# Sparse attention with the values as weights and the probabilities weighted ahead of them

## The chip, the cores and the metric

The kernel runs on one core of a Trainium2 chip. The metric is the device time of one execution in microseconds; lower is better. Three runs of the kernel before took 1941.85, 1943.86 and 1944.75 us, a median of 1943.86.

## The reference

The kernel computes two blocks of two transformer layers each for one sequence of 512 tokens of width 1024. The change touches one part, the sparse attention of the second layer: 16 heads of 64 columns in 4 groups that share keys and values. Three branches (compressed keys, selected keys, a window) are weighted by gates and added. With 512 tokens the selected branch takes all 8 blocks and the window is 512 wide, so both are causal attention over all keys, with keys and values of their own.

```python
def nsa_attention(h, w_in, w_out, rel_bias, k_cmp, v_cmp, k_slc, v_slc, k_win, v_win):
    proj = h @ w_in
    q = proj[..., :H * d].reshape(B, T, G, R, d)
    gates = jax.nn.sigmoid(proj[..., H * d:]).reshape(B, T, G, R, 3)
    ...
        p_c = jax.nn.softmax(jnp.where(valid_c, s_c, NEG), axis=-1) * valid_c
        o_c = jnp.einsum('bgrqn,bgnd->bqgrd', p_c, v_cmp)
        ...
        p_s = jax.nn.softmax(s_s, axis=-1)
        o_s = jnp.einsum('bgrqk,bgqkd->bqgrd', p_s, vs)
        ...
        o_w = jnp.einsum('bgrqk,bgkd->bqgrd', p_w, vw)
        o = gi[..., 0:1] * o_c + gi[..., 1:2] * o_s + gi[..., 2:3] * o_w
    ...
    return o @ w_out
```

## The kernel before

The program is one hand-ordered list of instructions for each engine, tied by semaphores. PE is TensorE, DVE VectorE, ACT ScalarE; SP issues the loads, POOL is not used. Large products are "tiles" of 512 output columns, numbered in the order of the program (`tile_mm`, line 462): a tile takes two halves of weights of 1 MB, each loaded by SP into `raw`, rounded into `wH` by ACT (`hi`) and split into a rest `wL` by DVE (`lo`), and each product is three matmuls (`three`, lines 439 to 441). PSUM has 8 banks; even tiles write banks 0 to 3, odd ones 4 to 7. Tiles 27 and 28 make the queries, tile 29 and 30 are the output product of the attention (weights b_out).

The sparse attention stands between tile 28 and tile 29 (`nsa_pe`, `nsa_dve`, `nsa_act`, lines 1863 to 2162). Queries are cut in blocks i = 0 to 3 of 128; block i sees (i + 1) x 128 keys. For each i, group g of four heads r, and branch b (selected, window) there are heads (b, r). A unit is what fills one PSUM bank: one head for i = 3 (four key blocks) or i = 2 (three), two heads for i = 1, four for i = 0; 32, 32, 16 and 8 units, 88 in all, in the order of `GROUPS`. For each unit u:

- PE, `scores`: two matmuls for each head (`ksH`, `ksL`, lines 1875 and 1877) into bank u % 2.
- DVE, `bias_max` (line 1994): scales, adds the bias, writes `sB` in SBUF and leaves the maximum in `nm`.
- ACT, `exps` (line 2120): exponential from `sB` into `pB`, without a sum.
- PE, `turn` (line 1889): a transpose for each 128x128 block into a bank, and ACT, `copy_out` (line 2127), takes it into `ptB`.
- PE, `values` (line 1919): for each head and key block the transposed probabilities are the weights and the values the moving operand, 64 columns and a column of ones that gives the sum of the exponentials. fp32 takes two passes, each an instruction with its own weight load.

For each group and branch DVE (`out_unit`, lines 2008 to 2030) takes the reciprocal of that sum, multiplies it by the gate, scales the result by it and adds it into `oB`; the compressed branch (line 1906) is a third summand. After the four groups of a query block its `oB` is transposed by PE (line 1959), rounded into `hH` by ACT (line 2141) and split into `hL` by DVE (line 2074): the `tail`. The compressed branch has its own small chain four times (`c_scores`, `c_mask`, `c_exp`, `c_norm`, `c_turn`, `c_copy`, through tile `sc`). Ahead of the stage and at its end PE runs matmuls that nobody reads (`fill_halves`, `fill_rounded`, `fill`).

Of the kernel before, what the change touches and what calls it, by code (L numbers as in the profile page):

```python
# [186 lines left out]
def place(nc, ctx):  # L187
# [81 lines left out]
    t("vB", [P, NT, 2 * GRP, HD + 1], "misc")  # L269
# [21 lines left out]
    t("oB", [P, 2, GRP, 4 * HD], "ada")  # L291
    t("ptB", [P, 2, T], "ada", 8 * K)
    t("sc", [P, 2, HEADS, 32], "ada", 12 * K)
    t("sB", [P, 2, T], "scr")
    t("pB", [P, 2, T], "scr", 4 * K)
    s("cx", [P, 4, 16])
    s("wr", [P, 4, 4])
    t("ot", [P, 4 * HD], "misc", 14720)
# [54 lines left out]
def program(nc, d, out):  # L353

    ctx = ExitStack()
    with ctx:
# [105 lines left out]
        def tile_mm(pe, a, n0, tok=False, hbase=None, between=None, halves=(0, 1), at=0):  # L462
# [31 lines left out]
            for j in halves:  # L494
                pe.wait_ge(w_lo, n0 + j + 1)
                if j == 1 and a in DONE0:
                    for m in range(4):
                        for kk in range(4):
                            last = block(j, kk, m)
                        if m < 3:  # L500
                            last.then_inc(m_done, 1)

                    last.then_inc(half_used, 1)
                    continue
# [3 lines left out]
                for kk in range(1 if ahead else early if j == 0 else 0, 4):  # L508
                    if hbase is not None:
                        pe.wait_ge(h_lo, min(hbase + 4 * j + kk + 1, KC * 9) if a == 63 else hbase + 4 * j + kk + 1)  # L510
                    for m in range(4):
                        if (a, j, kk, m) == (29, 0, 0, 3):

                            pe.wait_ge(y_lo, 8 + 8)
                        last = block(j, kk, m)
                    if between and j == 1 and kk == at:
                        between()
# [3 lines left out]
        DONE0 = {7: 0, 30: 15, 51: 30, 52: 33, 53: 36, 54: 39, 56: 42, 60: 45, 66: 48, 68: 51, 72: 54}  # L521
        MLP_DONE0 = (3, 18)
# [68 lines left out]

        def fill_rounded(pe, b):

            for _ in range(4):
                pe.matmul(bank[0:HD, b, :], hH[:, 0, 0:HD], hL[:, 0, :], start=True, stop=True)
            for _ in range(4):
                pe.matmul(bank[0:32, b, :], hH[:, 0, 0:32], hL[:, 0, :], start=True, stop=True)
# [1178 lines left out]
        UNITS, FIRST, LAST = [], {}, {}  # L1776
        for i, g in GROUPS:
            if i == 0:
                split = [[(b, r) for b in range(2) for r in (e, e + 2)] for e in range(2)]
            elif i == 1:  # L1780
                split = [[(b, e), (b, e + 2)] for b in range(2) for e in range(2)]
            else:
                split = [[(b, r)] for b in range(2) for r in range(4)]
            FIRST[i, g] = len(UNITS)
            UNITS += [(i, g, (i + 1) * P, heads) for heads in split]
            LAST[i] = len(UNITS) - 1
        UN = len(UNITS)
        SCORED = [sum(len(x[3]) for x in UNITS[:u + 1]) for u in range(UN)]
        OF_BRANCH = {(x[0], x[1], b): u for u, x in enumerate(UNITS) for b, r in x[3]}

        BEGIN = [1, FIRST[0, 0] - 6, FIRST[2, 0] - 6, FIRST[1, 0] - 6]
        TURN = [LAST[3] + 7, LAST[0] + 7, LAST[2] + 5, LAST[1] + 5]


        n_mm, n_max, n_exp, n_t, n_pt, n_pv = (sem(n) for n in ("n_mm", "n_max", "n_exp", "n_t", "n_pt", "n_pv"))
        n_w, n_o, n_sum = sem("n_w"), sem("n_o"), sem("n_sum")


        x_mm, x_s, x_sub, x_exp, x_sum, x_w, x_t, x_pt = (sem(n) for n in (
            "x_mm", "x_s", "x_sub", "x_exp", "x_sum", "x_w", "x_t", "x_pt"))  # L1800
        sB, pB, ptB, oB, cx, wr, cmask = (sb[n] for n in ("sB", "pB", "ptB", "oB", "cx", "wr", "cmask"))


# [6 lines left out]
        def parts(u):  # L1810


            i, g, w, heads = UNITS[u]
            n0 = SCORED[u] - len(heads)
            return [(n0 + q, slice(q * w, (q + 1) * w), (((i * GRP + g) * 2 + b) * 4 + r) % 64, b, r)
                    for q, (b, r) in enumerate(heads)]

        def o_unit(i, g, b):

            return GROUPS.index((i, g)) * 3 + (b if (i, g) != GROUPS[0] else (b - 1) % 3)  # L1820
# [8 lines left out]
        def q_hi_act(act, a, mid):  # L1829
            for m in range(4):  # L1830
# [31 lines left out]

        def nsa_pe(pe):
            def scores(u):
                i, g, w, heads = UNITS[u]
                if u >= 2:
                    pe.wait_ge(n_max, SCORED[u - 2])
                else:

                    pe.wait_ge(acc_free[0], 4 * 14 + u + 1)  # L1870

                pe.wait_ge(ks_lo, 1 if g == 0 and all(b == 0 for b, r in heads) else g + 2)
                for n, part, c, b, r in parts(u):
                    more = min(part.stop + P, T) if i == 0 else part.stop
                    pe.matmul(bank[:, u % 2, part.start:more], q_stack(4 * g + r, i),  # L1875
                              ksH[:, b, g, 0:more - part.start], start=True, stop=False)
                    last = pe.matmul(bank[:, u % 2, part], q_stack(4 * g + r, i), ksL[:, b, g, 0:w],  # L1877
                                     start=False, stop=True)
                last.then_inc(n_mm, 1)

            def turn(u):
                pe.wait_ge(n_exp, SCORED[u])
                if u < 2:

                    pe.wait_ge(acc_free[0], 4 * 14 + 2 + u + 1)
                if u >= 2:
                    pe.wait_ge(n_pt, u - 1)
                for j in range(len(UNITS[u][3]) * UNITS[u][2] // P):
                    last = pe.transpose(bank[:, 2 + u % 2, j * P:(j + 1) * P], pB[:, u % 2, j * P:(j + 1) * P],  # L1889
# [3 lines left out]
            opened = [0]  # L1893

            def o_bank(ou):
                if ou >= 2 and ou == opened[0]:
                    pe.wait_ge(n_o, ou - 1)
                opened[0] = max(opened[0], ou + 1)
                return bank[:, 4 + ou % 2, :]

            def compressed(i, g):
                k = ORDER.index(i)
                if g == 0:
                    pe.wait_ge(x_pt, k + 1)
                    pe.wait_ge(vb_ev, 4)
                pe.matmul(o_bank(o_unit(i, g, 0))[:, 0:256], comp_flat(k)[:, g * P:(g + 1) * P], sb["vblk"][:, g, :],
                          start=True, stop=True).then_inc(n_pv, 1)

            def values(u):


                i, g, w, heads = UNITS[u]
                if u == FIRST[i, g] and u > 0:
                    compressed(i, g)
                pe.wait_ge(n_pt, u + 1)
                for q, (n, part, c, b, r) in enumerate(parts(u)):
                    o = o_bank(o_unit(i, g, b + 1))
                    for j in range(i + 1):
                        last = pe.matmul(o[:, r * (HD + 1):(r + 1) * (HD + 1)],  # L1919
                                         ptB[:, u % 2, part.start + j * P:part.start + (j + 1) * P],  # L1920
                                         vB[:, j, b * GRP + g, :], start=j == 0, stop=j == i)
                    if OF_BRANCH[i, g, b] == u and (q + 1 == len(heads) or heads[q + 1][0] != b):
                        last.then_inc(n_pv, 1)
                if u == OF_BRANCH[GROUPS[0] + (1,)]:
                    compressed(i, g)

            def c_scores(k, heads=range(HEADS)):
                i = ORDER[k]
                if k > 0:
                    pe.wait_ge(x_pt, k)  # L1930
                if k == 3:

                    pe.wait_ge(y_lo, 8 + 4)
                for hd in heads:
                    g = hd // 4

                    last = pe.matmul(bank[:, 6 + hd % 2, (hd // 2) * 64:(hd // 2 + 1) * 64]
# [5 lines left out]
            def c_turn(k):  # L1943
                pe.wait_ge(x_w, 3 * (k + 1))
                for g in range(GRP):
                    last = pe.transpose(bank[:, 6, g * P:(g + 1) * P], comp_flat(k)[:, g * P:(g + 1) * P], ident[:, :])
                last.then_inc(x_t, 1)

            def tail(k):
                if k == 3:  # L1950
                    fill(pe, bank[:, 0, :], 4)
                pe.wait_ge(n_o, 3 * GROUPS.index((ORDER[k], 3)) + 3)

                pe.wait_ge(x_pt, 3 if k < 2 else 4)
                if k >= 1:
                    pe.wait_ge(y_lo, 8 + 2 * k)
                for r in range(2):
                    for h in range(4):
                        last = pe.transpose(bank[:, 6 + r, h * P:(h + 1) * P],
                                            oB[:, k % 2, 2 * r + h // 2, (h % 2) * P:(h % 2 + 1) * P], ident[:, :])  # L1960
                    last.then_inc(y_t, 1)


            for u in range(-2, UN + 5):
# [1702 lines left out]
```

## Time and profile before

| | |
|---|---|
| median of three runs | 1943.86 us |
| the profiled execution | 1944.34 us |
| its span, first to last instruction | 1942.5 us |
| busy in the span: PE, weight loads, DVE, ACT | 1901.9, 1575.5, 1170.3, 867.5 us |
| mean granted clock of TensorE | 0.998 |
| sparse attention, end of tile 28 to start of tile 29 | 752.3 to 941.45 us |

The profile is one execution of the program. Busy times overlap between engines. PE's matmul durations are modelled from start to drain and overlap, so the distance of two starts says what one costs. The granted clock is a share of full speed; TensorE's levels are 1.2 and 2.4 GHz.

### The profile page before, as it was taken

Reading aid. Unit: us, or ns where it says so; the run is one execution under the profiler, and the core shown is the slowest. Engines: PE = TensorE matmul, PEld = TensorE weight load, DVE = VectorE, ACT = ScalarE, POOL = GpSimd, SP = SyncE. Lnnn points to the kernel's source line nnn. Section 1 sums busy time; section 2 is a strip of 40 time slices with the busy share of each in tenths; the row PEclk is TensorE's granted clock in tenths of the full one; section 3 lists DMA queues with packets and bytes.
Section 4 is the critical chain, followed back from the end, with each engine's and each line's share of the span. In section 5 each row is a group of like instructions: output and inputs, shape, how many; then the busy total and the mean of one; then the engine's idle time right before and its main releaser. Section 6 shows DMA issues by size and latency. Waiting matters only on the chain.

```text
span 1942.5 us, 24621 instructions
## 1 busy us (share of the span) xinstructions
PE 1901.9 (98%) x9386; PEld 1575.5 (81%) x9387; DVE 1170.3 (60%) x2080; ACT 867.5 (45%) x1407; POOL 0.2 (0%) x4
## 2 busy tenths in 40 slices
PE   7999999999999999999999999999999999999999
PEld 6777788888888887889888888888878888787887
DVE  7677786556657486666553343346743554867464
ACT  4347543222233574657442223135344434668453
POOL 0000000000000000000000000000000000000000
PEclk9999999999999999999999999999999999999999
DMA  9841354555553340000222222322221231242021
GB/s 366 306 171 44 129 191 180 205 184 195 193 189 135 108 152 22 1 1 2 88 93 93 94 101 88 106 86 87 99 75 66 87 136 65 87 137 80 1 98 65
DMA packets 42569, 223.86 MB, mean 115 GB/s; under 512 B 4540, under 2 KB 5308, under 8 KB 23918
## 3 DMA queue, kind: packets, MB, share of 16 engines
q1 hardware_dynamic: 42098, 222.37, 31.6%
q8 instruction: 56, 0.92, 0.2%
q10 hardware_dynamic: 380, 0.28, 0.1%
q14 instruction: 35, 0.29, 0.0%
HBM read 219.45 MB, written 3.19 MB: 115 GB/s over the span
## 4 chain that ended last, share of the span: by engine, by line
PE 87%; DVE 6%; ACT 3%; DMA 3%; issue 1%; SPq 0%; DVEq 0%; ACTq 0%
PE bank L439 24%; PE bank L441 24%; PE bank L440 24%; PE bank L1919 3%; DMA raw<-wts_d 2%; PE bank L1889 1%; PE bank L3228 1%; PE bank L1875 1%; PE bank L907 1%; PE bank L2540 1%; PE bank L1877 1%; PE bank L927 1%; ACT wH L411 1%; DVE wL L416 1%; DVE tmp L653 1%
## 5 line engine op out<-in xcount | busy, mean ns | idle before, releaser
L439 PE MATMUL bank<-hH,wH 128*128 128x512 f32 x1208 | 472.9, 391 | 1.9 <-DVE wL L416 1.3
L441 PE MATMUL bank<-hH,wL 128*128 128x512 f32 x1208 | 470.2, 389 | 0.0
L440 PE MATMUL bank<-hL,wH 128*128 128x512 f32 x1208 | 470.1, 389 | 0.0
L1192 ACT ACTIVATE wH<-raw 128x2048 fp32r<-128x2048 f32 x64 | 122.7, 1917 | 463.6 <-PE bank L441 463.6
L1237 DVE TENSOR_TENSOR wL<-raw,wH 128x2048 fp32r<-128x2048 f32 x64 | 146.6, 2291 | 268.9 <-ACT wH L1192 268.9
L439 PEld LDWEIGHTS bank<-hH,wH 128*128 128x128 f32 x1208 | 226.8, 188 | 50.8 <-ACT qT L1459 1.7
L441 PEld LDWEIGHTS bank<-hH,wL 128*128 128x128 f32 x1208 | 226.7, 188 | 47.4
L440 PEld LDWEIGHTS bank<-hL,wH 128*128 128x128 f32 x1208 | 226.8, 188 | 47.2 <-issue 0.5
L416 DVE TENSOR_TENSOR wL<-raw,wH 128x2048 fp32r<-128x2048 f32 x71 | 162.6, 2290 | 133.0 <-ACT wH L411 132.7
L411 ACT ACTIVATE wH<-raw 128x2048 fp32r<-128x2048 f32 x76 | 145.4, 1913 | 162.1 <-PE bank L441 120.2
L441 PE MATMUL bank<-aH,wL 128*128 128x512 f32 x512 | 199.2, 389 | 0.0
L439 PE MATMUL bank<-aH,wH 128*128 128x512 f32 x512 | 199.2, 389 | 0.0
L440 PE MATMUL bank<-aL,wH 128*128 128x512 f32 x512 | 199.2, 389 | 0.0
L439 PE MATMUL bank<-wH,hH 128*128 128x512 f32 x300 | 124.0, 413 | 1.0 <-DVE vA L1027 0.5
L441 PE MATMUL bank<-wH,hL 128*128 128x512 f32 x300 | 118.0, 393 | 0.0
L440 PE MATMUL bank<-wL,hH 128*128 128x512 f32 x300 | 117.7, 392 | 0.0
L440 PEld LDWEIGHTS bank<-aL,wH 128*128 128x128 f32 x512 | 96.1, 188 | 20.1
L441 PEld LDWEIGHTS bank<-aH,wL 128*128 128x128 f32 x512 | 96.1, 188 | 19.9
L439 PEld LDWEIGHTS bank<-aH,wH 128*128 128x128 f32 x512 | 96.1, 188 | 19.9
L780 DVE SCALAR_TENSOR_TENSOR x<-bank,mods,x 128x512 f32<-128x512 f32 (+1 forms) x83 | 57.0, 727 | 65.7 <-PE bank L441 65.4
L1919 PEld LDWEIGHTS bank<-vB,ptB 128*128 128x128 f32 x640 | 82.9, 193 | 13.9 <-ACT ptB L2127 6.5
L786 DVE CUSTOM_DVE_ANT_0 adab<-adab,cb 128x1024 f32<-128x1024 f32 x72 | 85.0, 1221 | 14.5 <-DMA adab<-ada_d 14.4
(422 smaller groups left out, 2748.8 us busy)
## 6 DMA issues: line engine op xcount, KB each, us to landing
raw<-wts_d SPq DMA_DIRECT2D x140, 1024.0 KB, 4.9
adab<-ada_d SPq DMA_DIRECT2D x72, 512.0 KB, 5.8
adac<-ada_d SPq DMA_DIRECT2D x24, 512.0 KB, 6.3
adaP<-ada_d SPq DMA_DIRECT2D x3, 2048.0 KB, 26.6
bt<-bias_rows SPq DMA_DIRECT2D x4, 1024.0 KB, 10.1
x<-x_d SPq DMA_DIRECT2D x2, 1024.0 KB, 8.6
adaP<-ada_d SPq DMA_DIRECT2D x2, 1024.0 KB, 13.0
peF<-ple_d SPq DMA_DIRECT2D x2, 1024.0 KB, 5.9
```

The source lines that it names most:

```text
L411: act.activation(wH[:, n % 2, :], raw[:, n % 2, :], ACT.Copy).then_inc(w_hi, 1)
L416: dve.tensor_tensor(wL[:, n % 2, :], raw[:, n % 2, :], wH[:, n % 2, :].bitcast(F32), ALU.subtract).then_inc(w_lo, 1)
L439: pe.matmul(o, l[0], r[0], start=start, stop=False)
L440: pe.matmul(o, l[0], r[1], start=False, stop=False)
L441: return pe.matmul(o, l[1], r[0], start=False, stop=stop)
L653: dve.scalar_tensor_tensor(out=tmp[:, nth(p, c) % 3, part], in0=x[:, c, part], scalar=scale(c), in1=rstd[:, part], op0=ALU.mult, op1=ALU.m ...
L780: dve.scalar_tensor_tensor(out=x[:, c0 + m, part], in0=o[:, part], scalar=gate(c0 + m), in1=x[:, c0 + m, part], op0=ALU.mult, op1=ALU.add) ...
L786: return dve.tensor_tensor_reduce(slot, slot, sb["cb"][:, :], 1.0, 0.0, ALU.mult, ALU.add, dst)
L907: pe.matmul(bank[:, u % 2, 0:w], qT[m * HD:(m + 1) * HD, h, i * P:(i + 1) * P], kT[m * HD:(m + 1) * HD, h, 0:w], start=True, stop=True).th ...
L1192: act.activation(wH[:, n % 2, :], raw[:, n % 2, :], ACT.Copy).then_inc(w_hi, 1)
L1237: dve.tensor_tensor(wL[:, n % 2, :], raw[:, n % 2, :], wH[:, n % 2, :].bitcast(F32), ALU.subtract).then_inc(w_lo, 1)
L1919: last = pe.matmul(o[:, r * (HD + 1):(r + 1) * (HD + 1)], ptB[:, u % 2, part.start + j * P:part.start + (j + 1) * P], vB[:, j, b * GRP + g ...
```

## The change

The units stay, but the four units of one (i, g, b) (for i = 1 of one (i, g), for i = 0 two) form a set, and what is summed is turned round: DVE divides by the sum and multiplies by the gate in SBUF, ahead of the transpose; the values are the weights (64 columns) and two heads' transposed probabilities move side by side (256 columns), head pair e in partitions 64 e to 64 e + 63; all three branches and key blocks accumulate in one PSUM bank for each (i, g), already in the layout of `hH` and `hL`. So the ones column, `out_unit`, `oB` and the transposes of the tail go. The sums of the exponentials come from ACT's accumulator. Transposed probabilities of i = 0 and 1 are copied by DVE instead of ACT. `pB` gets four slots, `ptB` several buffers, one in the second half of `raw`, so that SP loads the second half of b_out after the last use of it (`RAW_FREE`). Tile 28's second half runs output block by output block, with the gates' transposes and the first scores between; the last set's values and compressed branch stand inside tile 29, which no longer waits for all of the output at once. `vblk` is cleared by POOL. The fillers around the stage go. Later waits on `y_lo` and `y_hi` count 8 more, since the rests are 16 now.

```diff
-    t("vB", [P, NT, 2 * GRP, HD + 1], "misc")
+    t("vB", [P, NT, 2 * GRP, HD], "misc")
...
                 if j == 1 and a in DONE0:
+                    if between:
+                        for m in range(4):
+                            block(j, 0, m)
+                        between()
                     for m in range(4):
-                        for kk in range(4):
+                        for kk in range(1 if between else 0, 4):
                             last = block(j, kk, m)
                         if m < 3:
                             last.then_inc(m_done, 1)
+                            if after:
+                                after(m)
...
+                    if a == 29:
+                        pe.wait_ge(y_lo, Y0 + A_DONE[(4 * j + kk) // 2])
...
+        BEGIN = [4, 15, FIRST[2] - 2, FIRST[1] - 6]
+        AT = {x: max(LAST[x] + 2, BEGIN[ORDER.index(x[0])] + 11) for x in GROUPS}
...
+        def n_scores(pe, u):
+            i, g, w, heads = UNITS[u]
+            if u >= 2:
+                pe.wait_ge(n_max, SCORED[u - 2])
...
+            for r, part, b in todo:
+                pe.matmul(o[:, part], q_stack(4 * g + r, i), ksH[:, b, g, 0:w], start=True, stop=False)
+                last = pe.matmul(o[:, part], q_stack(4 * g + r, i), ksL[:, b, g, 0:w], start=False, stop=True)
+        def n_values(pe, s):
...
+            copied(pe, u0 + size - 1)
+            pt = ptB[PT[s]]
+            for b in (n,) if i >= 2 else range(2):
+                for j in range(i + 1):
+                    for e in range(2):
+                        if i >= 2:
+                            p = pt[:, e:e + 3:2, j * P:(j + 1) * P]
...
+                        last = pe.matmul(acc(x)[e * HD:(e + 1) * HD, :].rearrange("p (r q) -> p r q", r=2),
+                                         vB[:, j, b * GRP + g, :], p,
+                                         start=first and j == 0 and b == 0, stop=False, skip_group_check=True)
+        def n_compressed(pe, x):
...
+            for e in range(2):
+                last = pe.matmul(acc(x)[:, e * P:(e + 1) * P], sb["vblk"][:, g, e * P:(e + 1) * P],
+                                 comp_flat(ORDER.index(i))[:, g * P:(g + 1) * P], start=False, stop=True,
+                                 skip_group_check=True)
...
+            n_scores(pe, 2)
+            n_scores(pe, 3)
+            for t in range(UN):
+                turn(t)
+                if t + 4 < UN:
+                    n_scores(pe, t + 4)
+                for s, (i, g, n, u0, size) in enumerate(SETS):
+                    if u0 + size + 1 == t:
+                        n_values(pe, s)
+                for x in GROUPS:
+                    if AT[x] == t:
+                        n_compressed(pe, x)
+                for k in range(NT):
+                    if t == BEGIN[k]:
                         c_scores(k)
+                    if t == BEGIN[k] + 9:
+                        c_turn(k)
...
+            def over(u):
+                dve.wait_ge(n_exp, SCORED[u])
+                c, n = parts(u)[0][2], len(UNITS[u][3])
+                dve.reciprocal(rs[:, c:c + n], rs[:, c:c + n]).then_inc(n_den, 1)
+                dve.wait_ge(n_den, u + 1)
+                i, g, w, heads = UNITS[u]
+                for n, part, c, b, r in parts(u):
+                    last = dve.tensor_scalar(pB[:, u % 4, part], pB[:, u % 4, part], rs[:, c:c + 1],
+                                             gate[:, i, 4 * g + r, 1 + b:2 + b], ALU.mult, ALU.mult)
+                last.then_inc(n_sc, 1)
+            def copy_out(u):
+                dve.wait_ge(n_t, u + 1)
+                slot_wait(dve, u)
+                w = len(UNITS[u][3]) * UNITS[u][2]
+                dve.tensor_copy(slot(u), bank[:, TB[u % 2], 0:w]).then_inc(n_pt[1], 1)
...
+            bias_max(0)
+            gates()
+            q_lo_dve(dve, 28, [0])
+            over(0)
+            bias_max(1)
+            q_lo_dve(dve, 28, [1])
+            ks_dve(dve, 1)
+            bias_max(2)
+            for t in range(UN + 4):
+                if 0 <= t + 1 < UN:
+                    over(t + 1)
+                if t + 3 < UN:
+                    bias_max(t + 3)
...
+                for x in GROUPS:
+                    if t == AT[x] + 2:
+                        out_lo(x)
+                if t < UN and by_dve(t):
+                    copy_out(t)
...
+                if t in (UN - 3, UN - 2):
+                    dve.wait_ge(n_mm, UN)
+                    lo_part(dve, HALF0["b_out"], t - (UN - 3))
...
-                    act.activation(pB[:, u % 2, part], sB[:, u % 2, part], ACT.Exp, bias=nm[:, c:c + 1],
-                                   scale=-1.0).then_inc(n_exp, 1)
+                    act.activation(pB[:, u % 4, part], pB[:, u % 4, part], ACT.Exp, bias=nm[:, c:c + 1], scale=-1.0,
+                                   accum_out=rs[:, c:c + 1]).then_inc(n_exp, 1)
...
+            for t in range(UN + 4):
...
+                if t + 2 < UN:
+                    exps(t + 2)
+                if t < UN and not by_dve(t):
+                    copy_out(t)
...
+                if n == HALF0["b_out"] + 1:
+                    sp.wait_ge(n_pv, RAW_FREE)
...
-            pe.wait_ge(kc_ev, 1)
-            fill_halves(pe, 4)
-            fill_rounded(pe, 4)
-            pe.wait_ge(vb_set, 2)
+            tile_mm(pe, 28, N_B1, between=gate_rows, after=begin)
             nsa_pe(pe)
-            fill(pe, bank[:, 0, :], 3)
-            pe.wait_ge(y_lo, 8 + 7)
-            tile_mm(pe, 29, HALF0["b_out"])
+            tile_mm(pe, 29, HALF0["b_out"], between=lambda: n_last(pe), after=lambda m: n_clear(pe, m))
```

## Rows read from the trace of the kernel before

**Rows 1.** Stretches: length, busy PE, PEld, DVE, ACT, POOL, clock, DMA, GB/s.

```profile
752.30:941.50 189.20, 176.71 (x1404) 163.56 (x1403) 134.59 (x464) 124.93 (x247) 0.00 (x0) 0.99 0.01 1
767.00:770.00 3.00, 1.20 (x9) 1.11 (x9) 2.96 (x6) 1.79 (x4) 0.00 (x0) 1.00 0.00 0
770.00:773.50 3.50, 3.50 (x18) 3.31 (x18) 3.13 (x9) 2.31 (x5) 0.00 (x0) 0.51 0.01 2
200.00:210.00 10.00, 9.81 (x52) 6.38 (x51) 9.57 (x29) 6.75 (x19) 0.00 (x0) 1.00 0.16 40
```

**Rows 2.** Waits from 750 to 945: us in total, times, longest one.

```profile
ACT ptB L2127 <- PE bank L1889: 53.1, 61, 2.8
DVE sB L1994 <- PE bank L1877: 42.2, 46, 2.0
```

**Rows 3.** Timeline from 764 to 790: start, duration, engine, line, operation.

```profile
775.74 0.60 PE L1889 MATMUL bank<-ident,pB 128*128 128x128 f32 x4
...
776.66 1.00 PE L1919 MATMUL bank<-vB,ptB 128*128 128x65 f32 x8
...
777.50 0.60 PE L1889 MATMUL bank<-ident,pB 128*128 128x128 f32 x4
...
788.09 0.68 DVE L1994 CUSTOM_DVE_ANT_0 sB<-bank,bt 128x512 f32<-128x512 f32 x1
...
788.70 0.69 DVE L1994 CUSTOM_DVE_ANT_0 sB<-bank,bt 128x512 f32<-128x512 f32 x1
```

**Rows 4.** Groups by line and shape, 750 to 945, DVE: busy us, mean ns.

```profile
L2030 DVE TENSOR_TENSOR oB<-oB,ot 128x256 f32<-128x256 f32 x32 | 13.6, 425 | 1.1
...
L2024 DVE TENSOR_TENSOR oB<-bank,cx 128x256 f32<-128x256 f32 x15 | 6.3, 419 | 1.9 <-PE bank L1959 1.9
...
L2074 DVE TENSOR_TENSOR hL<-bank,hH 128x512 fp32r<-128x512 f32 x8 | 5.2, 686 | 1.8 <-ACT hH L2141 1.6
```

**Rows 5.** Stretch 749.2 to 941.5, tile wr alone, then tile sc.

```profile
749.20:941.50 192.30, 24.61 (x96) 0.00 (x0) 0.99 0.01 1
...
749.20:941.50 192.30, 12.35 (x48) 7.27 (x48) 16.67 (x32) 4.87 (x8) 0.99 0.01 1
```

**Rows 6.** Timeline of PE around the beginning and the end of the stage.

```profile
743.94 0.48 PE L439 MATMUL bank<-hH,wH 128*128 128x512 f32 x1
...
752.66 1.95 PE L589 MATMUL bank<-x,ident 128*64 128x256 f32 x16
...
755.51 1.09 PE L597 MATMUL bank<-hL,hH 128*32 128x512 f32 x4
756.44 0.40 PE L1875 MATMUL bank<-ksH,qs 128*128 128x512 f32 x1
...
799.95 0.59 PE L1906 MATMUL bank<-vblk,sc 128*128 128x256 f32 x2
...
941.45 0.50 PE L439 MATMUL bank<-hH,wH 128*128 128x512 f32 x1 [0.31 <-DVE hL L2074]
```

**Rows 7.** Groups by line and shape of the whole kernel, DVE.

```profile
L3520 DVE TENSOR_SCALAR rpK<-rope,cols 128x512 f32<-128x512 f32 x2 | 0.9, 480 | 0.0
...
L3526 DVE TENSOR_SCALAR epsK<-bank 128x512 f32<-128x512 f32 x1 | 0.7, 691 | 0.4 <-ACT rstd L638 0.4
...
L1721 DVE TENSOR_SCALAR gt<-gt 124x256 f32<-124x256 f32 x2 | 0.6, 296 | 0.1
...
L2754 DVE RECIPROCAL rs<-rs 128x1 f32<-128x1 f32 x16 | 2.5, 157 | 0.0
```

**Rows 8.** Groups by line of the whole kernel, ACT.

```profile
L2120 ACT ACTIVATE pB<-sB,nm 128x512 f32<-128x512 f32 (+3 forms) x128 | 67.0, 555 | 4.0 <-DVE nm L1994 3.9
...
L2127 ACT ACTIVATE ptB<-bank 128x512 f32<-128x512 f32 (+1 forms) x88 | 49.1, 558 | 54.0 <-PE bank L1889 53.1
...
L1083 ACT ACTIVATION_READ_ACCUMULATOR pA<-sA,nm 128x1 f32 x64 | 12.0, 187 | 0.0
```

**Rows 9.** DMA issues on the page: count, KB each, us to landing.

```profile
raw<-wts_d SPq DMA_DIRECT2D x140, 1024.0 KB, 4.9
```

More of the change, by code:

```diff
@@ L460, in wpart, with tile_mm @@
             return wH[:, s, a:a + n], wL[:, s, a:a + n]
-        def tile_mm(pe, a, n0, tok=False, hbase=None, between=None, halves=(0, 1), at=0):
+        def tile_mm(pe, a, n0, tok=False, hbase=None, between=None, halves=(0, 1), at=0, after=None):
             def block(j, kk, m):
@@ L1782, in program @@
             else:
[L1783 to L1786, printed above, removed]
+                split = [[[(b, r)] for r in range(4)] for b in range(2)]
+            for n, heads in enumerate(split):
+                SETS.append((i, g, n, len(UNITS), len(heads)))
+                UNITS += [(i, g, (i + 1) * P, h) for h in heads]
+            LAST[i, g] = len(UNITS) - 1
@@ L1861, in ks_dve @@
                               ALU.subtract).then_inc(ks_lo, 1)
-        def nsa_pe(pe):
[L1864 to L1867, printed above, removed]
-                else:
[L1870 to L1887, printed above, removed]
+        def n_scores(pe, u):
+            i, g, w, heads = UNITS[u]
+            if u >= 2:
+                pe.wait_ge(n_max, SCORED[u - 2])
+            elif u == 0:
+                pe.wait_ge(kc_ev, 1)
+            else:
+                pe.wait_ge(g_e, 1)
+            pe.wait_ge(ks_lo, 1 if g == 0 and all(b == 0 for b, r in heads) else g + 2)
+            o = bank[:, SB[u % 2], :]
+            if i >= 2:
+                b, r = heads[0]
+                todo = [(r, slice(0, w), slice(b, b + 1))]
+            elif i == 1:
+                todo = [(heads[0][1], slice(0, 2 * w), slice(0, 2))]
+            else:
+                todo = [(heads[2 * e][1], slice(2 * e * w, 2 * (e + 1) * w), slice(0, 2)) for e in range(2)]
+            for r, part, b in todo:
+                pe.matmul(o[:, part], q_stack(4 * g + r, i), ksH[:, b, g, 0:w], start=True, stop=False)
+                last = pe.matmul(o[:, part], q_stack(4 * g + r, i), ksL[:, b, g, 0:w], start=False, stop=True)
+            last.then_inc(n_mm, 1)
@@ L1901, in compressed @@
[L1901 to L1925, printed above, removed]
@@ new lines, in c_mask @@
+                for e in range(2):
+                    part = bank[:, CB[e], :].rearrange("p (h r n) -> p r h n", r=2, n=32)[:, r]
+                    if r == 0:
+                        to = cmask[:, i, 0:32].rearrange("p (o n) -> p o n", o=1).to_broadcast([P, 8, 32])
+                    else:
+                        to = s2[:, e]
+                        dve.wait_ge(x_s, 6 * k + e + 1)
+                    dve.scalar_tensor_tensor(out=s2[:, e], in0=part, scalar=SCALE, in1=to, op0=ALU.mult,
+                                             op1=ALU.add).then_inc(x_s, 1)
```

477 lines of the change are left out of this document (227 added, 250 removed).

## The prediction

> **What bounds the kernel now.** I first looked for the stage that the change touches. The granted clock is full and the page gives PE 98% busy, so almost everywhere the kernel is a row of matmuls, and only the stretch of the sparse attention is rewritten: from the end of tile 28's matmuls (752.3 us) to the first matmul of tile 29 (941.45) [rows 1, 6]. In these 189.2 us PE is busy 176.7, weight loads 163.6, DVE 134.6, ACT 124.9 [rows 1]. The waits say who is late: ACT waits 53.1 us for PE's transposes and DVE 42.2 us for PE's scores [rows 2], while PE is idle for 12.5 us in all. So PE sets this stage. The timeline of one unit of four key blocks shows what it does in 1.76 us (775.74 to 777.50): four transposes and two score matmuls take 0.92, and the value matmuls 0.84 [rows 3]. These are eight passes of 0.105 us, and each moves only 65 columns behind a fresh load of 128 weights; the loads are busy 163.6 of the 189.2 us. That is what the change goes after.
>
> **PE after the change.** Before, 320 blocks cost two passes each: 640 x 0.105 = 67 us. Now one matmul takes two heads' blocks as 256 moving columns against 64 value columns, so 160 matmuls, 320 passes. The row nearest to it is the old filler: the same shape (64 weight columns, 256 columns moved, the two column halves in turn, fp32) ran 16 passes in 1.95 us from 752.66, the last 0.07 of it drain, so 1.88 / 16 = 0.1175 us each; without halves a pass of 256 columns takes 0.59 - 0.39 = 0.20 [rows 6]. I take 0.1175: 38 us, and keep 0.20 for a rival. An i = 3 unit then needs 0.92 + 4 x 0.1175 = 1.39 us, an i = 2 unit (three blocks) three quarters of it, 1.04, and i = 1 and i = 0 units, also four blocks but with more start-up, I put at 1.5 and 1.65. Over 32, 32, 16 and 8 units that is 44 + 33 + 24 + 13 = 114 us; the compressed branch (16 groups of four passes of 128 columns, half of 0.20 each and a little, 0.45) adds 7, its 80 scores and transposes, which stay, 9 at 0.11. Together 130 us on PE. The 32 output transposes and the fillers go.
>
> The halves of the array are entered and left with every set of values, 24 times. At the old filler the matmuls before and behind it follow at their usual distance: four passes start from 755.51 to 756.44, 0.23 each, and the next matmul is not late [rows 6]. The Trainium skill, TensorEngine Tiling (Array Packing), section Key Properties, says that changing the tiling mode drains the engine. By that rule I estimate one modelled matmul end, 0.28 us, for each of 48 changes, 13 us on PE, of which perhaps 5 would show where PE and DVE run level: 1935 in place of 1930. By the rows it is nothing, and I go by the rows.
>
> **DVE after the change.** It is the engine that is loaded instead, so this sum carries the forecast. From the 134.6 us of the stretch go the steps with wr (24.6), the sums into oB (13.6), the products with cx (6.3) and the old tails (5.2): 49.7, which leaves 85 [rows 1, 4, 5]. Four things are added. A following instruction that waits for nothing starts about 0.08 before the end of the one before (a reduction of 0.68 is followed after 0.61 [rows 3]), one that waits for its result about 0.03 behind it.
> - 88 reciprocals of the sums, one for each unit: 0.157 [rows 7] and 0.03, since the weighting waits for it: 16.7 us.
> - 128 weightings in place, one for each head, with two per-partition scalars. No row has two such scalars. With one, 128x512 takes 0.480 from SBUF [rows 7]; the row without one, 0.296 at 256 columns, leads at two elements a cycle to some 0.43 at 512, so a scalar costs about 0.05, and I take 0.53 at 512 and 0.33 at 128. At a start every 0.46, 0.40, 0.33 and 0.26 us for the four widths, 32 heads each: 46.6 us. Bounds: a second scalar free, 40 us; one element a cycle, as the row with a PSUM source (0.691 [rows 7]), about 67 us.
> - 24 copies of transposed probabilities (the units of i = 0 and 1), moved over from ACT: 0.69, the row with a PSUM source [rows 7], less 0.08: 14.6 us.
> - 16 rests of the output, half as wide as the old ones: 0.36 each, 5.8 us.
>
> Sum: 85 + 83.7 = 168 us of DVE, against 130 of PE. ACT gets 128 reads of the accumulator, at most 0.187 each, and loses the 24 copies: 67 + 24 + 49 - 14 and some 15 for the rest, 141 us at most [rows 8]. So the bound moves from PE to DVE. An i = 3 unit takes DVE 0.19 + 0.46 + 0.61 = 1.26 us against PE's 1.39; with three blocks the two are level near 1.05; an i = 1 or i = 0 unit, with two or four narrow heads and the copy, takes DVE some 2.2 or 2.7 against 1.5 and 1.65. In the long runs of i = 3 the compressed branch (16.67 / 4 = 4.2 us of DVE each time [rows 5]) and the key splits put DVE behind PE again.
>
> **Where the stage begins and ends.** Now the last 36 matmuls of tile 28 (from 743.94, 0.23 each [rows 6]) run output block by output block, with the gate transposes behind the first and scores of units 0 and 1 behind the second and third. The first scores are ready at 743.9 + 2 x 2.06 + about 1 = 749, so DVE starts at 749.2. With its gates, query and key splits between the first units, whose releasers on ACT arrive about when DVE comes to them, it loses about 1 us there. DVE must then finish all but 1.4 us (the last copy and two rests) before the weights of tile 29 are split: 749.2 + 166.6 = 915.8. To this I add the head's 1 us and 8 us of stalls: lumps of PE (1.88 us of values and 0.45 compressed behind one unit) that outrun the two score banks, about 4; the one slot of i = 0 that units (0,2) and (0,3) use in succession, where DVE's copy waits for PE's values, 1.5; and 2.5 at the end, where PE has nothing left but the last units and no filler. That gives 925 for tile 29's first matmul. Inside tile 29 now stand the last set's values and compressed branch, 16 x 0.1175 + 0.45 = 2.4 us. So 927.4 stands against 941.45: 14 us less. The bounds of the stalls are 2 and 20 us.
>
> **What hides, and what it costs uncovered.** The second half of b_out's weights lands later, because its buffer holds probabilities until set 17's values: it is behind SP's wait, with every later load queued behind it. Some 7 units of 2.2 us follow that set and 11 us of tile 29's first half, against 4.9 us from issue to landing [rows 9] and the split on ACT and DVE; it would cost only what goes beyond some 26 us, so I put it at nothing. The clearing of vblk goes to POOL beside tile 28's matmuls, DVE's copies into it have 2 us to spare; were POOL slower, each us would go on DVE's start. ACT's exponentials wait for one buffer less, since pB has four slots.
>
> **The sum.** The profiled execution took 1944.34 us (span 1942.5, 1.84 around it), the median of the runs is 1943.86, so nothing need be shifted: 1944.3 - 14 = 1930 us.
>
> **Rivals.**
> 1. The clock falls, and it ends slower. PE no longer sets the pace, and the fillers are gone. For: after 767 to 770, where PE was busy 1.20 of 3 us, the granted clock was 0.51 (the 1.2 GHz level) for 3.5 us [rows 1]. Against: between 200 and 210 DVE was busy 9.57 of 10 us, the loads 6.38, and the clock stayed full [rows 1]; the new gaps inside the stage are under a microsecond each. At the low level PE's 76% of DVE's time becomes 152%, so each us spent there costs 0.52. From 27 us on the gain is gone; half of the stage would give 1930 + 43 = 1973, a third 1959. The Trainium skill, TensorE: Matmul & The Clock Gate, section What's actually happening, says "the default state is throttled, and activity releases the throttle"; by that rule a thinner PE stage stands in danger, and the trace shows both sides of it. Chance 0.09.
> 2. The weightings run at one element a cycle. For: no row has two scalars. Against: the row with one keeps the double rate. DVE gets 21 us more: 1951, slower. Chance 0.06.
> 3. The column halves don't run beside each other, so the change doesn't do what it says: 320 x 0.20 = 64 us, no less than the old 67, and PE's i = 3 unit is back at 1.74. PE then sets i = 2 and 3 and DVE i = 0 and 1: 32 x 1.8 + 32 x 1.36 + 57 + 9 = 167 us from 753.6, with 8 us of stalls and 4 behind it 933: 1936. Against: the filler's row. Chance 0.08.
> 4. DVE is cheaper (second scalar free, stalls of 2 us): 1917. It belongs to the forecast's range.
>
> **How the numbers follow.** Forecast 0.74, its own range 1916 to 1942 (the scalars' lower bound with few stalls; stalls of 20 us). Rivals 0.09, 0.06 and 0.08, and 0.03 for a wait that I don't see. The range from 1916 to 1949 holds the forecast, rival 3 and the nearer part of rival 2. A measurement can tell some 0.2%, 3.9 us: faster means below 1940.0. Forecast and rival 3 give 0.77 faster; 0.08 within; 0.15 slower.
>
> **What would show it.** Right: DVE busy over 90% of the stage, the weighting at about 0.53 us for 512 columns, value passes 0.11 to 0.12 apart, first scores near 749, tile 29 near 925, clock near 1.0. Wrong: PE idle small and DVE waiting for scores (rival 3, or mode changes), a clock well under 1 (rival 1), weightings of 0.7 to 0.8 us (rival 2), or DVE waiting for ACT's exponentials.

## The result, and the profile after

The changed kernel takes 1937.7 us (median of ten runs, 1934.85 to 1938.89) against 1943.68 (ten runs as well); the ratio is 0.9968 with an interval from 0.9958 to 0.9978. That is 6 us less, where 14 were forecast. The profiled execution took 1938.47 us, its span is 1936.5.

The stage, in the view by stretches (columns as in [rows 1]); first the whole stage, then the 8 us ahead of the longest fall of the clock, then five stretches that a fall takes up nearly whole:

```profile
749.20:934.85 185.65, 160.03 (x972) 108.03 (x971) 163.40 (x566) 121.58 (x354) 0.00 (x0) 0.93 0.02 7
754.00:762.00 8.00, 3.84 (x19) 2.23 (x18) 7.03 (x17) 5.99 (x13) 0.00 (x0) 1.00 0.00 0
762.40:777.40 15.00, 12.98 (x54) 9.31 (x54) 10.66 (x29) 6.96 (x15) 0.00 (x0) 0.54 0.01 2
848.60:851.00 2.40, 2.40 (x11) 0.99 (x10) 2.33 (x9) 1.37 (x5) 0.00 (x0) 0.50 0.03 7
875.50:878.60 3.10, 2.83 (x12) 2.01 (x14) 3.06 (x11) 1.68 (x8) 0.00 (x0) 0.55 0.00 0
886.00:889.20 3.20, 3.20 (x18) 1.72 (x16) 2.17 (x9) 1.33 (x5) 0.00 (x0) 0.51 0.00 0
906.60:909.60 3.00, 3.00 (x14) 1.72 (x14) 2.65 (x12) 1.78 (x5) 0.00 (x0) 0.50 0.00 0
```

Of 185.65 us PE is busy 160.0 now, some of it at the lower clock, and DVE 163.4: no engine is busy throughout. The granted clock, 0.99 over the stage before [rows 1], is 0.93, which is some 26 us at the lower level (185.65 x 0.07 / 0.5). It fell five times. Ahead of the first, longest fall PE was busy 3.84 of 8 us, with gaps of 1.71 and 2.15 us in which it waited for DVE. The gaps ahead of the falls at 886 and 906 were shorter, 0.91 and 0.90 us at the longest.

The groups of DVE by line and shape, from 735 to 950 us (columns as in [rows 4]):

```profile
L2055 DVE TENSOR_SCALAR pB<-pB,rs,gate 128x512 f32<-128x512 f32 x32 | 17.5, 546 | 1.2
L2063 DVE COPY ptB<-bank 128x512 f32<-128x512 f32 x24 | 16.4, 684 | 3.0 <-PE bank L1947 3.0
...
L2055 DVE TENSOR_SCALAR pB<-pB,rs,gate 128x384 f32<-128x384 f32 x32 | 15.3, 480 | 1.2
...
L2055 DVE TENSOR_SCALAR pB<-pB,rs,gate 128x256 f32<-128x256 f32 x32 | 11.8, 410 | 0.6
...
L2051 DVE RECIPROCAL rs<-rs 128x1 f32<-128x1 f32 x64 | 10.0, 157 | 1.0 <-ACT pB L2163 0.5
...
L2055 DVE TENSOR_SCALAR pB<-pB,rs,gate 128x128 f32<-128x128 f32 x32 | 8.9, 343 | 0.3
...
L2124 DVE TENSOR_TENSOR hL<-bank,hH 128x256 fp32r<-128x256 f32 x16 | 6.7, 419 | 5.2 <-ACT hH L2183 5.2
```

These are the terms of the sum, nearly as put down: weightings 546 ns at 512 columns (0.53) and 343 at 128 (0.33), reciprocals 157, copies 684 (0.69), rests 419.

Next, the timeline of DVE; the bracket is the idle time ahead of the instruction and what ended it. These five are the longest waits behind DVE's first step in the stage:

```profile
772.11 0.76 DVE L2087 SCALAR_TENSOR_TENSOR sc<-bank,cmask 128x256 f32<-128x256 f32 x2 [2.18 <-PE bank L1999]
...
778.30 0.69 DVE L2043 CUSTOM_DVE_ANT_0 pB<-bank,bt 128x512 f32<-128x512 f32 x1 [2.40 <-PE bank L1921]
...
843.74 0.69 DVE L2063 COPY ptB<-bank 128x512 f32<-128x512 f32 x1 [3.03 <-PE bank L1947]
...
891.08 0.56 DVE L2043 CUSTOM_DVE_ANT_0 pB<-bank,bt 128x384 f32<-128x384 f32 x1 [2.83 <-PE bank L1921]
...
912.07 0.56 DVE L2043 CUSTOM_DVE_ANT_0 pB<-bank,bt 128x384 f32<-128x384 f32 x1 [2.71 <-PE bank L1921]
```

And PE's timeline, first one set of values inside the stage, then the beginning of tile 29:

```profile
777.56 0.48 PE L1920 MATMUL bank<-ksH,qs 128*128 128x512 f32 x1
...
778.46 0.48 PE L1920 MATMUL bank<-ksH,qs 128*128 128x512 f32 x1
...
781.59 1.95 PE L1947 MATMUL bank<-ptB,vB 128*64 128x256 f32 x16
783.46 0.66 PE L1986 MATMUL bank<-ident,pB 128*128 128x128 f32 x4
783.92 0.50 PE L1920 MATMUL bank<-ksH,qs 128*128 128x512 f32 x1
784.26 0.39 PE L1921 MATMUL bank<-ksL,qs 128*128 128x512 f32 x1
784.58 0.66 PE L1986 MATMUL bank<-ident,pB 128*128 128x128 f32 x4
...
934.85 0.47 PE L439 MATMUL bank<-hH,wH 128*128 128x512 f32 x1 [1.12 <-issue]
...
937.47 0.39 PE L441 MATMUL bank<-hH,wL 128*128 128x512 f32 x1
937.79 1.95 PE L1947 MATMUL bank<-ptB,vB 128*64 128x256 f32 x16
939.67 0.71 PE L1958 MATMUL bank<-sc,vblk 128*128 128x128 f32 x4
940.13 0.48 PE L439 MATMUL bank<-hH,wH 128*128 128x512 f32 x1
```

Sixteen value passes run from 781.59 to 783.46, 0.117 us each. Tile 29 begins at 934.85, and what stands inside it, 937.79 to 940.13, takes 2.34 (2.4 was put down). So 937.2 stands against 941.45 [rows 6]: the stage gave 4.3 us. The other 1.6 us of the profiled execution's 5.9 lie far behind the stage, where the code is the same: in the execution of before the clock gave way once between 1440 and 1460 us, in this one it didn't.

The same stretch in the kernel before, then in the changed one:

```profile
1440.00:1460.00 20.00, 20.00 (x69) 13.34 (x70) 5.01 (x9) 10.27 (x22) 0.00 (x0) 0.91 0.11 47
```

```profile
1440.00:1460.00 20.00, 20.00 (x77) 13.74 (x76) 8.00 (x11) 10.76 (x22) 0.00 (x0) 1.00 0.14 46
```

### The profile page after: what moved, and what is told of

It reads as the page before. It is cut to its first block, busy times and chain, and to the rows that moved or that the text cites. A ratio compares the mean times of both kernels' runs of the same rounds, so it can differ in the third digit from the quotient of the medians.

```text
span 1936.5 us, 23870 instructions
## 1 busy us (share of the span) xinstructions
PE 1883.9 (97%) x8965; PEld 1518.8 (78%) x8965; DVE 1198.8 (62%) x2182; ACT 866.1 (45%) x1519; POOL 1.2 (0%) x5
## 4 chain that ended last, share of the span: by engine, by line
PE 85%; DVE 8%; ACT 3%; DMA 2%; issue 2%; SPq 0%; DVEq 0%; ACTq 0%
PE bank L439 24%; PE bank L441 24%; PE bank L440 24%; PE bank L1947 1%; DMA raw<-wts_d 1%; DVE pB L2043 1%; PE bank L3281 1%; PE bank L907 1%; PE bank L2593 1%; PE bank L1986 1%; PE bank L927 1%; DVE pB L2055 1%; DVE wL L416 1%; DVE tmp L653 1%; DVE ptB L2063 1%
## 5 line engine op out<-in xcount | busy, mean ns | idle before, releaser
L2163 ACT ACTIVATE pB<-pB,nm 128x512 f32<-128x512 f32 (+3 forms) x128 | 71.2, 558 | 34.5 <-DVE nm L2043 34.3
```

The costliest lines, as they stand in the source:

```text
L2163: act.activation(pB[:, u % 4, part], pB[:, u % 4, part], ACT.Exp, bias=nm[:, c:c + 1], scale=-1.0, accum_out=rs[:, c:c + 1]).then_inc(n_ex ...
```

## The experiments

For each kernel the same three numbers were read from its trace: the start of DVE's first score step (about 749), tile 29's first matmul, and the sum of all idle times that DVE's timeline shows between them. What is left of the stretch is DVE's own work with its small gaps. The first time in the table is the median of a kernel's runs; the last four columns belong to its one profiled execution, which can lie beside the median, as for slot and best4.

| kernel | time, us | ratio to before (interval) | profiled, us | tile 29 | DVE waits | rest |
|---|---|---|---|---|---|---|
| changed kernel | 1937.70 | 0.9968 (0.9958 to 0.9978) | 1938.47 | 934.85 | 17.7 | 168.0 |
| after_again | 1935.46 | 0.9961 (0.9948 to 0.9974) | 1934.60 | 929.35 | 12.2 | 168.1 |
| after_third | 1938.06 | 0.9959 (0.9946 to 0.9973) | 1938.06 | 934.50 | 17.6 | 167.9 |
| fill_head | 1934.21 | 0.9954 (0.9940 to 0.9967) | 1933.24 | 929.70 | 12.4 | 167.9 |
| fill_all | 1940.24 | 0.9979 (0.9970 to 0.9988) | 1940.48 | 934.98 | 16.7 | 169.0 |
| slot | 1932.47 | 0.9942 (0.9928 to 0.9955) | 1935.39 | 931.75 | 15.1 | 167.9 |
| no_gate | 1932.16 | 0.9936 (0.9922 to 0.9950) | 1932.05 | 928.36 | 18.5 | 160.5 |
| copies_act_i1 | 1928.31 | 0.9918 (0.9905 to 0.9932) | 1928.39 | 923.32 | 14.0 | 160.0 |
| copies_act | 1928.01 | 0.9906 (0.9891 to 0.9922) | 1927.22 | 923.91 | 19.6 | 155.0 |
| best3 | 1926.24 | 0.9905 (0.9890 to 0.9919) | 1926.16 | 919.58 | 10.8 | 159.6 |
| best4 | 1921.40 | 0.9881 (0.9866 to 0.9897) | 1924.15 | 919.02 | 14.4 | 155.0 |
| best5 | 1923.82 | 0.9897 (0.9881 to 0.9912) | 1923.40 | 916.75 | 12.6 | 155.2 |
| values_twice | 1962.08 | 1.0086 (1.0070 to 1.0101) | 1964.38 | 957.47 | 38.6 | 169.3 |

**The changed kernel again, unaltered.**

> The changed kernel itself, unaltered, beside the others on the same chip, as their yardstick: 1937 to 1939 us, ratio to the kernel before 0.9968 within 0.001. If its clock falls in the same five stretches (from about 762, 848, 876, 886 and 906 us) they belong to the order of the work; if elsewhere, to chance.

> The changed kernel once more as the yardstick of these runs. If the length of the clock's falls is what differs between executions of one kernel, then tile 29's first matmul comes at 929 to 935 again, DVE's waits from 749 on sum up to 12 to 18 us, and the start less these waits stays at 168 us of DVE's work within half a microsecond.

The work of DVE is 168 us in all three executions, to a tenth. The waits are not: 17.7, 12.2 and 17.6, and tile 29 comes 5.5 us earlier in the second. Its head, in stretches of 6 us:

```profile
756.00:762.00 6.00, 3.13 (x11) 1.95 (x12) 5.11 (x13) 4.69 (x10) 0.00 (x0) 0.68 0.00 0
762.00:768.00 6.00, 4.48 (x16) 3.01 (x15) 5.78 (x16) 4.52 (x9) 0.00 (x0) 0.50 0.00 1
768.00:774.00 6.00, 6.00 (x46) 4.63 (x46) 5.12 (x17) 2.96 (x9) 0.00 (x0) 0.97 0.01 3
```

Here the clock fell at 758 and was back soon after 768, before the compressed scores were through; DVE's waits behind it were 0.50 and 0.55 us, where the first execution has 2.18, 0.37 and 2.40. Of the later falls those from 848 and 886 come again, at 844 and 882, at the same places of the work, as all of it is 4 us earlier; those from 875 and 906 are missing (DVE waits 1.19 us behind the latter's place in place of 2.71), and one at 922 is new. So neither guess of the first expectation is right alone: the falls come behind gaps that the order of the work makes, but whether one comes, and how long it lasts, differs from one execution to the next.

This gives pairs of one place with a fall ahead of it and without. From after_again two waits, the first behind the fall at 882, the second where the fall is missing, and from fill_head, an experiment told below that changes nothing there, the wait at the place of the first, without a fall:

```profile
886.61 0.56 DVE L2043 CUSTOM_DVE_ANT_0 pB<-bank,bt 128x384 f32<-128x384 f32 x1 [2.66 <-PE bank L1921]
...
906.07 0.56 DVE L2043 CUSTOM_DVE_ANT_0 pB<-bank,bt 128x384 f32<-128x384 f32 x1 [1.19 <-PE bank L1921]
```

```profile
887.44 0.56 DVE L2047 CUSTOM_DVE_ANT_0 pB<-bank,bt 128x384 f32<-128x384 f32 x1 [1.19 <-PE bank L1921]
```

Over the three executions of the changed kernel and fill_head, the first place has 2.66 to 2.83 us with a fall and 1.19 without, the second 2.60 and 2.71 with and 1.19 twice without.

**A filler in PE's waits, at the head, then also behind.**

```diff
                 else:
                     copied(pe, u - 2)
+                    for _ in range(FILL.get(u, 0)):
+                        pe.matmul(bank[:, TB[u % 2], :], q_stack(0, 3), ksH[:, 0, 0, 0:T], start=True, stop=True)
+                pe.wait_ge(n_sc, u + 1)
```

The wait on `n_sc` moves behind the filler. fill_head has FILL = {2: 8, 3: 6, 4: 5, 5: 5, 6: 4}; fill_all has 71 more matmuls in the units 41 to 45, 57 to 65 and 72 to 76.

> One matmul form repeated (a score matmul into the bank that the next transposes overwrite) in PE's waits of units 2 to 6 only: 8, 6, 5, 5, 4 of them. Theory A (the granted clock falls for 15 us after 762 because PE idles at the head, and PE at half speed is what DVE then waits for): the clock stays at 1.00 between 762 and 778, DVE's waits of 2.18, 0.37 and 2.40 us there shrink to about 1.5 together, so 3.5 us less, about 1934. Rival B (the lumps of PE work cost the same at either clock, DVE waits for their order): clock up, time unchanged within 1 us, 1937 to 1939.

> The same filler also in PE's waits of units 41 to 45, 57 to 65 and 72 to 76, ahead of the four later falls of the clock. Theory A: no stretch at half clock is left, DVE's waits at 888 to 891 (2.83) and 910 to 912 (2.71) shrink too, 7 us less in all, about 1930.5; DVE idle in the stage 10 instead of 17.7 us. Rival B: the clock is up and the time is within 1 us of 1937.7, or above it, since the fillers delay PE's lumps.

The head of fill_head, in the same stretches:

```profile
756.00:762.00 6.00, 4.48 (x14) 3.47 (x15) 5.07 (x13) 4.38 (x10) 0.00 (x0) 0.72 0.01 3
762.00:768.00 6.00, 6.00 (x31) 4.51 (x30) 5.78 (x15) 4.54 (x9) 0.00 (x0) 1.00 0.01 1
768.00:774.00 6.00, 6.00 (x45) 4.58 (x44) 5.16 (x17) 3.09 (x8) 0.00 (x0) 1.00 0.00 0
```

One fall of 3.4 us from 758 on is left, and the five profiled executions with this filler (fill_head, fill_all, best3 to best5) agree in that, while the eight without it have 10 to 20 us at the lower level there. That the fall lasts because PE idles is shown by this; why it still begins at 758 is not. Tile 29 comes at 929.70, 5.15 us earlier than in the first execution, but that is more than theory A may claim. At the head the waits fell from 4.95 to 2.63 us, 2.3 in place of the 3.5 expected; 3.2 come from 888 and 910, where the filler does nothing and this execution happened to have no fall. The times alone would not show it: 1934.2 against 1935.5 to 1938.1 of the unaltered kernel, with intervals that overlap. And the filler is not free: behind it DVE waits 0.73 and 1.90 us for scores, more than in after_again, whose clock was back by itself.

For fill_all both theories had a part that fell. From 762 to 928 no 2 us stretch is under full clock, nearly as A says, but the time is not 7 us less. It is 2.5 us more than that of the changed kernel, though the intervals of the ratios overlap, and clearly more than fill_head's:

```profile
749.20:935.00 185.80, 168.98 (x1073) 121.40 (x1071) 164.47 (x566) 122.24 (x354) 0.00 (x0) 0.98 0.02 7
```

PE is busy 169.0 of 185.8 us, where fill_head has 156.7 of 180.3, and DVE's waits for scores are more in number, 10 against 6. So PE has less room than I thought, and the later falls cost less than the fillers that would prevent them.

**Another buffer for the last set of i = 0.**

```diff
+            elif (i, g) == (0, 3):
+                PT.append(1)
             elif i == 0:
                 PT.append(2)
```

> The last set of i = 0 gets another buffer for its transposed probabilities (the one in raw, free by then), so that DVE's copy doesn't wait for the values of the set before. Theory A/B alike: the one wait of 3.03 us at 840.7 (copy for values) goes, but the compressed scores that stand in PE's queue there remain; 2 to 3 us less, about 1935. If instead the next scores come late all the same, DVE waits for these in its place and the time stays at 1937.7.

The wait of 3.03 us is gone and nothing at its place came instead; the fall from 848 us, which stood right behind it, is absent as well. Tile 29 comes at 931.75, 3.1 us earlier than in the first execution, with the long fall at the head and those near 886 and 906 still there. The median, 1932.5, is under the 1935 expected; the profiled execution was the slowest of the five.

**The second scalar.**

```diff
-                                             gate[:, i, 4 * g + r, 1 + b:2 + b], ALU.mult, ALU.mult)
+                                             None, ALU.mult)
```

> Leaves out the gates of the selected and window branches: the weighting has one per-partition scalar in place of two. Theory A (a scalar costs 0.05 to 0.066 us, and DVE's sum sets the pace): 512 columns take 0.48 in place of 0.546, 128 x 0.06 = 7 us less on DVE, 5 to 7 us less in the time. Rival D (the second scalar rides along): the durations stay at 0.54, the time too.

The groups of its weightings:

```profile
L2055 DVE TENSOR_SCALAR pB<-pB,rs 128x512 f32<-128x512 f32 x32 | 15.6, 487 | 1.1
...
L2055 DVE TENSOR_SCALAR pB<-pB,rs 128x128 f32<-128x128 f32 x32 | 7.0, 283 | 0.3
```

The output is not the reference's, since two gates are left out. The second scalar costs 0.06 us, at 512 columns (546 to 487) as at 128 (343 to 283): theory A, and near the 0.05 that the prediction took. DVE's work falls by 7.5 us, from 168.0 to 160.5. How much of it reaches tile 29 depends on the execution beside it: 6.1 to 6.5 us by the two with the same fall at the head, which have the later falls near 886 and 906 that this one lacks, and 1.0 by after_again, whose waits at the head were 4.4 us shorter. With the waits that stand behind these falls taken out I estimate 4 us by either way; the rest is waited away. The median is 3.3 to 5.9 us under those of the unaltered kernel, so the 5 to 7 expected was somewhat high.

**The copies back on ACT, 16 of them, then all 24.**

```diff
         def by_dve(u):
-            return UNITS[u][0] <= 1
+            return UNITS[u][0] == 0
```

copies_act returns False.

> The 16 copies of the i = 1 units go back from DVE to ACT. If DVE's sum sets the pace (theory A): 16 x 0.61 = 9.8 us leave DVE and 16 x 0.58 = 9.3 us are added to ACT, which is busy 121.6 of 185.65 us; PE's 1.5 us a unit comes next, so about 8 us less, 1930. Rival C (the order of ACT's exponentials and copies, or PE at half clock, holds the units back): less than 3 us gained, 1935 to 1938.

> All 24 copies on ACT, those of i = 0 too. Beside the run with the 16 of i = 1 moved (1928.3): 8 x 0.61 = 4.9 us more leave DVE, and the wait of 4.67 for the values of the set before goes to ACT. Theory A: 3 to 6 us under that run, 1922 to 1925. Rival C: with the wait in ACT's queue the exponentials behind it come late and DVE waits for them instead, no gain, 1927 to 1930.

copies_act_i1 takes 8 us off DVE's sum, and its time is 7 to 10 us under the unaltered kernel's, where rival C has less than 3: work taken off DVE shortens the stage. ACT has the room:

```profile
749.30:923.30 174.00, 154.57 (x972) 105.65 (x971) 154.69 (x550) 126.55 (x368) 0.00 (x0) 0.94 0.02 7
```

All 24 take 5 us more off DVE, but this execution had 20 us of half clock at the head, DVE waited 19.6 us, and the time is the same. Two of its six runs took 1921.4 and 1921.6 us, so I read it as A with the clock against it, no more than that.

**The value matmuls twice.**

```diff
-                    for e in range(2):
+                    for e in (0, 1, 0, 1):
```

Every product then counts twice, so the sums in PSUM are not the reference's.

> Every pair of value matmuls is issued twice: 320 passes more, 320 x 0.1175 = 37.6 us of PE. Theory A (DVE's 168 us set the pace, PE has slack): a unit of i = 3 then needs 1.86 us of PE against DVE's 1.26, the narrow ones still less than DVE's; 5 to 12 us more than the yardstick, with the clock at 1.00 nearly throughout, since PE idles less. Rival E (PE is still the bound, by its lumps and its in-order waits): most of the 37.6 us shows, over 25 more.

DVE's waits in the stage:

```profile
DVE pB L2043 <- PE bank L1921: 24.6, 14, 4.4
DVE ptB L2063 <- PE bank L1947: 5.6, 1, 5.6
```

Of the 37.6 us 22.6 to 28.1 show, by tile 29 of the three unaltered executions. Theory A's 5 to 12 is wrong, rival E has it nearly. Nor was the clock full throughout: it was low for nearly 14 us at the head and 7 near 860. A's range did not follow from its own unit times: 32 x (1.86 - 1.26) for i = 3 and 32 x (1.39 - 1.05) for i = 2 are 30 us, less what DVE does beside them, 16.7 us if all of the compressed branch falls there: 13 to 30. One set of i = 3 takes PE 8.06 us here (779.56 to 787.62), 2.0 a unit in place of 1.86.

Part of the difference can be read from PE's timeline of the changed kernel above. Where PE runs free, scores follow each other 0.90 us apart (777.56, 778.46), and the weight loads for the transposes at 778.11 begin 0.23 us ahead of them. From 783.46 to 784.58 the same work takes 1.12: there the loads themselves wait for DVE's weighting, begin at 784.58, 0.05 us behind its end, and stand in front of their transposes. So 1.12 holds exposed weight loads and waits for DVE together, and these runs don't part them.

**Together.** best3 joins the fillers of fill_head, the buffer of slot and the copies of copies_act_i1; best4 takes all 24 copies; best5 also splits the compressed scores:

```diff
+                    if k != 1 and t == BEGIN[k] - 1:
+                        c_scores(k, range(HEADS // 2))
                     if t == BEGIN[k]:
-                        c_scores(k)
+                        c_scores(k, range(HEADS) if k == 1 else range(HEADS // 2, HEADS))
```

> Three edits together: the 16 copies of i = 1 on ACT, the other buffer for the last set of i = 0, and the filler matmuls in the waits of units 2 to 6. If the three act on different stretches, they add up: 1928.3 - 4 (the wait of 4.67 us for values at 836.7) - 3 (half clock from 758 to 769) = 1921. If PE's lumps behind the head are the next bound, only 1925.

> As best3, but all 24 copies on ACT. 8 x 0.61 = 4.9 us more leave DVE. If DVE's sum still bounds: 1922. If ACT's queue or PE's lumps bound by now: 1926 as best3.

> best4 with the 16 compressed score matmuls of three of the four query blocks in two halves, in two successive units, so that a lump of 1.87 us becomes two of 0.94. If the lumps make DVE wait for scores (0.73, 1.9 and 1.14 us behind them): 2 us under best4. If they only move the wait to the next unit: the same as best4.

best3 comes out at 1926.2, above both of its guesses and nearer to the second, 1925: in the medians the three gains don't add up. Its tile 29 comes at 919.58, 9.8 us ahead of after_again's, its time only 9.2 us ahead. best4 takes 1921.4 us, ratio 0.9881 (0.9866 to 0.9897), the fastest of all:

```profile
749.70:919.00 169.30, 153.90 (x1000) 108.27 (x999) 150.33 (x543) 130.81 (x378) 0.00 (x0) 0.98 0.02 7
```

PE is busy 153.9 of 169.3 us, at a clock of 0.98, DVE 150.3 and ACT 130.8. For best5 the split took the waits for the compressed scores down from 1.14 to 0.24 and 0.25 us. At one of the two places the wait for the unit ahead fell as well, from 1.45 to 0.62; at the other it rose from 0.57 to 1.44, so there the wait only moved. Tile 29 comes 2.3 us earlier than in best4, but the time isn't less; its interval and best4's overlap, and whether the split helps stays open.

## Why the prediction was right and wrong

**Right.** The load moved from PE to DVE, and work taken off DVE shortens the stage (copies_act_i1), though PE is close behind: 37.6 us more of it still show 22.6 to 28.1. DVE's sum, the carrier of the forecast, was put at 168 us with 166.6 ahead of tile 29; measured are 168.0 ahead of tile 29 and a copy and a rest of 1.0 behind it. The first scores came at 749.1 (749.2 predicted). The column halves run beside each other, 0.117 us a pass in place of 0.20 (rival 3 falls). The weightings keep the double rate (rival 2 falls). The matmuls show little of the changes of tiling: behind the values the next one starts on time (783.46, 939.67), and ahead of them the first pass comes 0.09 us late (937.79 behind a matmul of 0.23 that started at 937.47). Over 24 sets that is 2 us. The Trainium skill, TensorEngine Tiling (Array Packing), section Key Properties, says that such a change drains the engine; the 13 us estimated by that rule are not in these rows. PE never waited for the second half of b_out, and the clearing of vblk took POOL 0.95 us beside tile 28.

**Wrong.** The step that failed is the term of the stalls: "8 us of stalls" and a head of 1 us, 9 in all with an upper bound of 20, measured 17.7, 12.2 and 17.6. With 1.4 us more of work ahead of tile 29 than the sum had there, that is the whole distance from 925 to 934.85. The signs agree: the clock is well under 1, and DVE is busy 88% of the stage, not over 90%. What the term consists of can be read by taking for each wait the shortest one that the changed kernel and fill_head showed at its place: at the head 1.05 (after_again) in place of 4.95, near 888 and 910 1.19 each (fill_head, after_again) in place of 2.83 and 2.71. So 7.1 us of the 17.7 went with the low clock, and 10.6 are left, near the 9 of the sum. Within these the terms were shuffled, so that this nearness is in part luck: waits for PE's lumps at full clock took 5.1 in place of 4, the buffer of i = 0 3.03 in place of 1.5, waits for ACT 2.5, where the sum had 1 at the head and nothing behind it, and the end nothing in place of 2.5.

So rival 1 was the one to take more seriously, and in another form. It stood at 0.09, since "the new gaps inside the stage are under a microsecond each" and since the clock stayed full between 200 and 210 us. At the head the gaps were longer, 1.71 and 2.15 us, and at 886 and 906 the clock fell behind gaps under a microsecond. The row from 200 to 210 was no case of a thin PE: PE was busy 9.81 of its 10 us [rows 1]. The low clock came as five stretches, and as part of the likeliest case.

Its price was off the other way. 26 us at the lower level by 0.52 would have been 13.5 us and nearly no gain; they cost some 7. By the prediction's own 152% a microsecond at the low level does 1/1.52 of the work and so loses 0.34, which makes 9; and DVE kept working through two of the short falls (2.33 of 2.40 us, 3.06 of 3.10). The Trainium skill, TensorE: Matmul & The Clock Gate, section What's actually happening, whose sentence I quoted, has the throttled state as the default, which activity releases. The traces agree: 10 to 20 us at the lower level at the head without the filler, 3.4 with it.

Rival 3's sum has a slip: 933 for tile 29 and the 2.4 us inside it give 1938, not 1936. That is what was measured, so the time alone would not have told it from the truth; the passes of 0.117 us do.

A second step may have been wrong without harm to the number: PE's 130 us. It takes 0.92 us a unit as if PE never waited, and where each step waits for DVE, 1.12 were seen. How much of this is PE's own work stays open.

Last, the profiled execution of before carried a fall near 1450 us, worth 1.6 us, that another execution may not have; after_again of the changed kernel has one there too, from 1440 us on. The forecast started from that execution and could not know it; a single profile of either kernel is uncertain by some 2 us from this alone.

## What to carry to other kernels

When the bound moves from TensorE to another engine, the stage loses its even stream of matmuls, and the clock with it: sum the gaps at the head, before the pipeline is full, and put a few microseconds of half clock into the likeliest case, not into a rival. An engine that is freed has less slack than its busy time says, as it now waits at every step and its work comes in lumps; doubling a part of its work is a cheap way to measure that slack. One profiled execution is not enough here: the same kernel ended the stage 5.5 us apart, as much as several of the edits are worth. And when work is moved onto an engine that becomes the bound, look whether the third one has room: the copies were better left on ACT.

## What the runs showed of the hardware

- The same kernel had its clock at the lower level for 10 us at the head of the stage in one execution and for nearly 14 in two others; with the later falls that moved tile 29 by 5.5 us.
- The second per-partition scalar in a weighting on DVE costs 0.06 us at all four widths (487 to 546 ns at 512 columns, 283 to 343 at 128).
- Filler matmuls that hold the clock up can cost more than the fall: 71 more of them brought tile 29 5.3 us later (934.98 against 929.70) and the median from 1934.2 to 1940.2 us.
